# The third-ranked expert shares its pass with the smallest one, the fourth gets 64 places, and the second projection runs by token group

## The chip, the cores and the metric

The kernel runs on one core of one Trainium2 chip. The metric is the device time of one execution in microseconds (us): the median of several runs, lower is better. Before the change three runs took 1704.73, 1709.39 and 1717.74 us.

## The reference, cut to what matters

Two groups of 128 tokens of width 1024 (a prompt and a sample) go through two layers with shared weights. Layer 0 is a bidirectional mLSTM with a dense SwiGLU. Layer 1 is a Conformer convolution module, whose second pointwise projection is 1024 x 1024, followed by a top-2-of-8 mixture of experts:

```python
def conv_mixer(h, w_pw1, w_dw, b_dw, norm_g, w_pw2):
    ...
    u = jax.nn.silu(rmsnorm(u, norm_g))
    return u @ w_pw2                       # the "second projection"

def swiglu(t, w1, w2):                     # D_FF = 3584
    u = t @ w1
    return (jax.nn.silu(u[..., :D_FF]) * u[..., D_FF:]) @ w2

def moe_ffn(h, w_router, w1, w2):          # 8 experts, top 2
    logits = (t @ w_router).astype(jnp.float32)
    top_v, top_i = lax.top_k(logits, TOP_K)
    probs = jax.nn.softmax(top_v, axis=-1)
    ...
    for e in range(N_EXPERTS):
        out = out + combine[:, e:e + 1] * swiglu(t, w1[e], w2[e])
```

Everything is float32. The 256 tokens make 512 choices of an expert, and only the chosen tokens of an expert have to be computed.

## The kernel before, in words

**Weights and ring.** SP streams all weights through a ring of 7 slots (`loaded` says that a slot is filled). One expert is 28 stages of 1.5 MB, each of 6 rows of 512 columns; 168 rows in all, seen as 21 blocks of 8: gate and up of the first 512 hidden columns, then gate, up and the second layer's rows of the columns before, in turn, and a last block of second-layer rows.

**Two ways to multiply.** A full pass serves 128 token places. ACT copies three rows (a "cut") into a rounded high part `w_hi` (L1003, L1059), DVE subtracts to get the low part `w_lo` (L1532, L1667), and PE makes three products of 128x512 per row (L1805 to L1807). Four cut buffers stand between them. A raw row serves 64 places instead: PE takes the float32 row as it lies in the ring, in two halves that write the two halves of a bank's partitions (L2159). No engine prepares it, but its slot stays taken until PE has used it (`halves_used`).

**Order of the experts.** DVE ranks the experts by tokens (expert 0 is always rank 0 and starts before the routing is known). Expert 0 and ranks 2, 3 and 4 get ordinary full passes of 128 places, one after another. Rank 1 comes last: a full pass for 128 places, a raw "side" pass over its own stages for 64 more, and beside it, block by block, ranks 5, 6 and 7 raw with 64 places each. Tokens that don't fit go to further ordinary passes (`OVER`), each of which loads its expert once more.

**Order of the loads.** In ordinary passes SP waits for `split_ready`, that is until DVE has split what lay in the slot. In the last pass `STREAM` sets the order; rank 1 has 2 slots, the raw experts share 5, and nearly every load waits for `halves_used`. SP works strictly in order: a load that waits holds back all behind it.

**Tokens.** POOL reads the next pass's token rows into `xi`; PE turns them (`gather`, L2146; `xs_turn`, L2215), ACT and DVE make `hg_hi` and `hg_lo`. At the end of the first mixer POOL has also zeroed the buffers `xg` and `yg`, one 512 KB store per step (L646, L649); ACT waits for all of these (`xg_zeroed`) before it starts on the mixer's output projection (L908).

**Second projection.** `down` takes each weight row for both token groups in turn (L1973). DVE then adds group 0 and group 1 to the residual (L1430, L1432), ACT and POOL make the norm, PE turns both groups (`norm_turn`, L1764), ACT and DVE write `hT` (L735, L740, L1218), and PE starts the router (L2102).

## Time and profile before

| | us |
|---|---|
| runs (three) | 1704.73, 1709.39, 1717.74 |
| median | 1709.39 |
| profiled execution: its own time | 1714.98 |
| profiled execution: span | 1713.3 |
| busy PE, DVE, ACT in the span | 1613.8, 1045.7, 770.1 |
| HBM read, over the span | 503.30 MB, 303 GB/s |

The span runs from the first to the last instruction of the profiled execution. A busy PE is not PE at its peak, since matmuls overlap; the distance from one start to the next is what a matmul costs. The first product of expert 0 starts at 761.85 us, the last raw block ends at 1684.86 us, so that the experts take 923 us of the span. The 224 expert loads of 1.5 MB are the 8 x 28 stages of 8 experts, each loaded once.

### The profile page before, as it was taken

The numbers are of one execution on the slowest core, as the hardware profiler recorded it, in microseconds if no ns is written. First come the engines' busy times: TensorE is split into PE (matmuls) and PEld (weight loads), VectorE is DVE, ScalarE is ACT, GpSimd is POOL, SyncE is SP. The second block draws the span as 40 slices with busy tenths as digits, with TensorE's granted clock in tenths as the row PEclk, the third lists the DMA queues.
The fourth block names the chain that finished last, engine by engine and source line by source line (L and its number), as shares of the span: only waits on it lengthen the run. The fifth ranks groups of instructions, "written<-read, shape, count | busy, mean of one in ns | idle before, by whom it ended". The sixth has DMA issues, their size and how long they took to land.

```text
span 1713.3 us, 25102 instructions
## 1 busy us (share of the span) xinstructions
PE 1613.8 (94%) x9902; PEld 1286.3 (75%) x9902; DVE 1045.7 (61%) x1366; ACT 770.1 (45%) x901; POOL 55.0 (3%) x99
## 2 busy tenths in 40 slices
PE   5999998899999899979999999999989999999993
PEld 3788886799999677558888888888867676666662
DVE  1677674565555398369999999999932333223223
ACT  2444444433333322257777777777722222222220
POOL 0011110000000000010000000000000000000001
PEclk8899999999999999989999999999999999999996
DMA  9476769545554755349999999999788999999994
GB/s 396 176 262 254 258 248 354 203 148 184 185 185 148 293 198 222 122 147 385 373 385 376 378 376 379 376 388 371 307 330 365 400 411 416 405 414 409 399 390 148
DMA packets 58724, 520.94 MB, mean 304 GB/s; under 512 B 6789, under 2 KB 7941, under 8 KB 14469
## 3 DMA queue, kind: packets, MB, share of 16 engines
q1 hardware_dynamic: 50400, 495.35, 73.5%
q0 software_dynamic: 4528, 16.26, 2.6%
q10 hardware_dynamic: 3700, 7.97, 1.3%
q8 instruction: 70, 1.15, 0.3%
q14 instruction: 26, 0.20, 0.0%
HBM read 503.30 MB, written 16.26 MB: 303 GB/s over the span
## 4 chain that ended last, share of the span: by engine, by line
PE 81%; DMA 8%; DVE 5%; ACT 3%; issue 2%; POOL 0%; DVEq 0%; SPq 0%; ACTq 0%; POOLq 0%
PE ps L1805 19%; PE ps L1807 18%; PE ps L1806 18%; PE ps L2159 11%; DMA ring<-moe 6%; PE ps L2081 3%; PE ps L1973 2%; DMA ring<-mix 2%; PE ps L1738 2%; PE ps L2071 1%; DVE w_lo L1667 1%; ACT w_hi L1059 1%; PE ps L1845 1%; DVE w_lo L1532 1%; PE ps L2237 1%
## 5 line engine op out<-in xcount | busy, mean ns | idle before, releaser
L1532 DVE TENSOR_TENSOR w_lo<-ring,w_hi 128x1536 fp32r<-128x1536 f32 x224 | 388.4, 1756 | 32.8 <-ACT w_hi L1003 32.4
L1003 ACT ACTIVATE w_hi<-ring 128x1536 fp32r<-128x1536 f32 x224 | 334.4, 1495 | 102.9 <-PE ps L1807 98.5
L1805 PE MATMUL ps<-w_hi,hg 128*128 128x512 f32 x624 | 249.6, 400 | 16.7 <-DVE w_lo L1667 7.9
L1667 DVE TENSOR_TENSOR w_lo<-ring,w_hi 128x1536 fp32r<-128x1536 f32 x56 | 96.7, 1756 | 266.5 <-ACT w_hi L1059 266.5
L1806 PE MATMUL ps<-w_lo,hg 128*128 128x512 f32 x624 | 245.9, 394 | 0.0
L1807 PE MATMUL ps<-w_hi,hg 128*128 128x512 f32 x560 | 220.7, 394 | 0.0
L1059 ACT ACTIVATE w_hi<-ring 128x1536 fp32r<-128x1536 f32 x56 | 81.1, 1481 | 224.8 <-DMA ring<-moe 222.1
L1807 PE MATMUL ps<-w_hi,hid 128*128 128x512 f32 x456 | 178.4, 391 | 0.0
L1805 PE MATMUL ps<-w_hi,hid 128*128 128x512 f32 x392 | 154.8, 395 | 1.9 <-DVE hid L1642 1.3
L1805 PEld LDWEIGHTS ps<-w_hi,hg 128*128 128x128 f32 x624 | 118.8, 190 | 47.4 <-DVE w_lo L1667 11.9
L1806 PE MATMUL ps<-w_lo,hid 128*128 128x512 f32 x392 | 153.1, 391 | 0.0
L1806 PEld LDWEIGHTS ps<-w_lo,hg 128*128 128x128 f32 x624 | 118.8, 190 | 23.9
L1805 PE MATMUL ps<-hg,w_hi 128*128 128x256 f32 x448 | 127.4, 284 | 5.8 <-ACT gate_b L748 5.8
L1438 DVE TENSOR_TENSOR w_lo<-ring,w_hi 128x1536 fp32r<-128x1536 f32 x56 | 96.2, 1756 | 58.8 <-ACT w_hi L930 58.8
L1807 PE MATMUL ps<-hg,w_lo 128*128 128x256 f32 x448 | 127.3, 284 | 0.0
L2159 PE MATMUL ps<-ring,xn 128*64 128x256 f32 x1120 | 124.2, 380 | 0.6 <-ACT so L1078 0.6
L1807 PEld LDWEIGHTS ps<-w_hi,hg 128*128 128x128 f32 x560 | 106.3, 190 | 22.6
L930 ACT ACTIVATE w_hi<-ring 128x1536 fp32r<-128x1536 f32 x56 | 80.7, 1485 | 68.7 <-PE ps L1807 68.7
L2159 PEld LDWEIGHTS ps<-ring,xn 128*64 128x64 f32 x1120 | 80.6, 137 | 40.4 <-issue 1.9
L2159 PE MATMUL ps<-ring,xs_a 128*64 128x256 f32 x896 | 100.2, 381 | 0.0
L1807 PEld LDWEIGHTS ps<-w_hi,hid 128*128 128x128 f32 x456 | 85.9, 188 | 18.5
L1805 PE MATMUL ps<-ring_r 128*128 128x256 f32 x336 | 98.0, 292 | 0.0
(309 smaller groups left out, 2541.8 us busy)
## 6 DMA issues: line engine op xcount, KB each, us to landing
ring<-moe SPq DMA_DIRECT2D x224, 1536.0 KB, 8.8
ring<-mix SPq DMA_DIRECT2D x92, 1024.0 KB, 6.3
ring<-ff SPq DMA_DIRECT2D x28, 1536.0 KB, 6.8
xg<-work POOLq DMA_DIRECT2D x10, 512.0 KB, 4.4
yg<-so ACTq DMA_DIRECT2D x6, 512.0 KB, 8.5
so<-xg POOLq DMA_DIRECT2D x6, 512.0 KB, 7.5
work<-c POOLq DMA_DIRECT2D x8, 257.0 KB, 4.5
c_out<-work ACTq DMA_DIRECT2D x8, 257.0 KB, 5.8
```

The costliest lines, as they stand in the source:

```text
L930: act.activation(w_hi[:, (2 * c + j) % W_BUFS, :], ring[:, slot(n), j * CUT * ROW:(j + 1) * CUT * ROW], ACT.Copy).then_inc(hi_ready, 1)
L1003: act.activation(w_hi[:, s % W_BUFS, :], ring[:, sl, s % 2 * CUT * ROW:(s % 2 + 1) * CUT * ROW], ACT.Copy).then_inc(hi_ready, 1)
L1059: act.activation(w_hi[:, s % W_BUFS, :], ring[:, sl, s % 2 * CUT * ROW:(s % 2 + 1) * CUT * ROW], ACT.Copy).then_inc(hi_ready, 1)
L1438: TT(w_lo[:, n % W_BUFS, :], ring[:, slot(ST_FF + c), j * CUT * ROW:(j + 1) * CUT * ROW], w_hi[:, n % W_BUFS, :].bitcast(f32), ALU.subtrac ...
L1532: TT(w_lo[:, s % W_BUFS, :], ring[:, slot(ST_MOE + s // 2), s % 2 * CUT * ROW:(s % 2 + 1) * CUT * ROW], w_hi[:, s % W_BUFS, :].bitcast(f32 ...
L1667: TT(w_lo[:, s % W_BUFS, :], ring[:, sl, s % 2 * CUT * ROW:(s % 2 + 1) * CUT * ROW], w_hi[:, s % W_BUFS, :].bitcast(f32), ALU.subtract).th ...
L1738: ins = pe.matmul(ps[32 * j:32 * j + 32, MODB, :], silu_c[:, k, :], w[:, j * ADA_COLS:(j + 1) * ADA_COLS], start=(k == 0), stop=(k == KD - 1))
L1805: pe.matmul(out, a_hi, b_hi, start=start, stop=False)
L1806: pe.matmul(out, a_hi, b_lo, start=False, stop=False)
L1807: return pe.matmul(out, a_lo, b_hi, start=False, stop=stop)
L2081: ins = pe.matmul(ps[:, UB + s % 2, j * T:(j + 1) * T], w[:, (j * KD + k) * P:(j * KD + k + 1) * P], hT[:, k, :], start=(k == 0), stop=(k ...
L2159: ins = pe.matmul(ps[h * SIDE:(h + 1) * SIDE, bank, col * n:(col + 1) * n], tokens_64, w[:, h * n:(h + 1) * n], start=start, stop=stop)
```

## The change

It does six things.

1. Rank 2 alone keeps an ordinary pass beside expert 0 (`MIDS = 1`). Rank 3 becomes "mid" of a new pass `pair_expert`: a full pass whose 21 blocks alternate with the raw blocks of rank 7, the smallest.
2. Rank 4 has 64 places and goes raw beside rank 1, with ranks 5 and 6. The last pass keeps its shape: one full, one side, three raw.
3. In the new pass mid has 4 slots, freed when a stage is split, and the raw expert 3 slots, freed when PE has used a stage. `PAIR_STREAM` sets the order of the loads.
4. In the last pass the first hidden copy (ACT) and its low part (DVE) come ahead of the splitting of the next block.
5. `second_projection` does all of group 0, then group 1; group 0's residual starts after its half, and PE turns group 0 between the last two stages of group 1.
6. `xg` and `yg` have one block more each and fewer that need no zeros: 16 stores of zeros in the mixer's 16 steps, where there were 13.

```diff
-OVER = (2 * G * P - 1) // (P + 1)
+OVER = 4
-MIDS = EXPERTS - 2 - SMALLS
+MIDS = 1
-BIG_RANK, MID_RANK, SMALL_RANK = 1, 2, 2 + MIDS
+BIG_RANK, MID_RANK, PAIR_RANK, SMALL_RANK = 1, 2, 3, 4
+PAIR = SMALLS
-XG_BLOCKS, YG_BLOCKS = ITEMS + 3, ITEMS + 4
-YG_ZERO = ORDINARY + 4
+XG_BLOCKS, YG_BLOCKS = ITEMS + 5, ITEMS + 6
+YG_ZERO = ORDINARY + 5
...
-HALVES = []
+HALVES = [(PAIR, _m) for _m in range(BLOCKS)]
...
+PAIR_STREAM = []
+for _m in range(BLOCKS):
+    for _w in ("mid", PAIR):
+        PAIR_STREAM += [(_w, st) for st in range(_m * KD // PER, (_m * KD + KD - 1) // PER + 1) if (_w, st) not in PAIR_STREAM]
+MID_SLOTS = 4
+PAIR_SLOTS = SLOTS - MID_SLOTS
...
@@ sync @@
+            for w, st in PAIR_STREAM:
+                k, turn = pair_place(w, st)
+                if turn == 0:
+                    sp.wait_ge(split_ready, loads * CUTS + (mid_cuts + 2 * (k - SLOTS + 1)))
+                elif w == "mid":
+                    sp.wait_ge(split_ready, loads * CUTS + (mid_cuts + 2 * (st - MID_SLOTS + 1)))
+                else:
+                    sp.wait_ge(halves_used, halves_done(PAIR, ((st - PAIR_SLOTS) * PER + PER - 1) // KD))
+                expert_stage(None, experts[w] * FC + st, k)
...
@@ scalar, new pass @@
+            def pair_expert(i):
+                big_high(i, 0, cuts_before(0), True)
                 xs_copy(0)
                 last_output(i)
                 for m in range(BLOCKS):
...
                     if kind == "up":
                         act.wait_ge(u_done, i * GROUPS + (FC + q + 1))
                         act.activation(th, ps[:, BIG_GATE, :], ACT.Tanh, scale=0.5).then_inc(e_done, 1)
+                    if m in SIDE_TURN:
+                        turn = SIDE_TURN.index(m)
+                        act.wait_ge(hid_turned, i * GROUPS + (turn + 1))
+                        act.activation(hid_hi[:, turn % 2, :], ps[:, PAIR_TURN, :], ACT.Copy).then_inc(hid_hi_ready, 1)
+                        small_hid_copy(PAIR, turn)
+                    if m < LAST:
+                        big_high(i, cuts_before(m), cuts_before(m + 1), True)
+                    if kind == "up":
+                        small_tanh_of(PAIR, q)
...
+                hg_high(i + 1)
...
@@ scalar, last pass @@
+                    if m == BIG_TURN[0]:
+                        big_hid_copy(i, 0)
                     if m < LAST:
                         big_high(i, cuts_before(m), cuts_before(m + 1))
...
-                    if m == BIG_TURN[0]:
-                        big_hid_copy(i, 0)
...
@@ vector @@
-            residual(2, ST_PW2 + N_PW2, 0.5)
+            residual(2, ST_PW2 + N_PW2, 0.5, pw2_first)
...
+                    if m == BIG_TURN[0]:
+                        hid_low(i, 0, BIG_GATE)
                     if m < LAST:
                         big_low(i, cuts_before(m), cuts_before(m + 1))
...
@@ tensor @@
+            def second_projection():
+                for g in range(G):
+                    for s in range(N_PW2):
+                        w = arrived(ST_PW2 + s)
...
+                        if g == G - 1:
+                            ins.then_inc(stage_used, 1)
+                            if s == N_PW2 - 2:
+                                turn_group(3, 0)
+                        elif s == N_PW2 - 1:
+                            ins.then_inc(pw2_first, 1)
...
+            def pair_expert(i):
+                pe.wait_ge(hg_ready, i + 1)
+                for m in range(BLOCKS):
+                    for r in range(m * KD, m * KD + KD):
+                        kind, q, k, half = EXPERT_ROWS[r]
+                        if kind == "gate" and k == 0 and q >= 1:
+                            pe.wait_ge(act_done, i * GROUPS + (FC + q))
+                        expert_row(i, r, BIG_GATE, BIG_UP)
+                        if r == CUT - 1:
+                            xs_turn(0)
+                    if m in SIDE_TURN:
+                        hid_turn(i, SIDE_TURN.index(m), PAIR_TURN)
+                        small_turn(PAIR, SIDE_TURN.index(m))
+                    if m == LAST:
+                        gather(i + 1)
+                    small_block(i, PAIR, m)
...
-            big_expert(items)
+            pair_expert(items)
+            big_expert(items + 1)
```

Below, a name in brackets is the semaphore that an instruction waits for; L numbers of the changed kernel are its own.

SP before, where the ordinary loads end and the last pass's begin: rank numbers are read (L585), then the loads follow (L562).

```order
L585 TENSOR_LOAD plan
L585 ISA x2
L590 ISA
L562 ISA [waits split_ready]
L562 DMA ring<-moe 128x3072
L590 REGISTER_ALU
```

SP of the change, inside the new pass: stages 5, 6 and 7 of both experts (L591), in the order raw 5, mid 6, raw 6, mid 7, raw 7.

```order
L591 ISA [waits halves_used]
L591 DMA ring<-moe 128x3072
L622 REGISTER_ALU
L591 ISA [waits split_ready]
L591 DMA ring<-moe 128x3072
L591 ISA [waits halves_used]
L591 DMA ring<-moe 128x3072
L622 REGISTER_ALU
L591 ISA [waits split_ready]
L591 DMA ring<-moe 128x3072
L591 ISA [waits halves_used]
L591 DMA ring<-moe 128x3072
```

Loads that wait for DVE's split and loads that wait for PE's use now stand in one queue by turns.

PE at the end of the second projection, before:

```order
L1973 MATMUL ps<-ring,work 128x512 [waits zs_ready]
L1973 MATMUL ps<-ring,work 128x512 x3
L1958 MATMUL ps<-cst,mod 128x128 [waits mod_ready,gateb_ready]
L1958 MATMUL ps<-cst,mod 128x128 x15
L1764 MATMUL ps<-cst,xn 128x128 [waits xn0_ready]
L1764 MATMUL ps<-cst,xn 128x128 x7
L1764 MATMUL ps<-cst,xn 128x128 [waits xn1_ready]
L1764 MATMUL ps<-cst,xn 128x128 x7
L2102 MATMUL ps<-hT,wr 8x256 [waits hT2_ready,hT1_ready,hT0_ready]
```

and of the change:

```order
L2074 MATMUL ps<-ring,work 128x512 x3
L1862 MATMUL ps<-cst,xn 128x128 [waits xn0_ready]
L1862 MATMUL ps<-cst,xn 128x128 x7
L2074 MATMUL ps<-ring,work 128x512 [waits loaded0]
L2074 MATMUL ps<-ring,work 128x512 x3
L2059 MATMUL ps<-cst,mod 128x128 [waits mod_ready,gateb_ready]
L2059 MATMUL ps<-cst,mod 128x128 x15
L1862 MATMUL ps<-cst,xn 128x128 [waits xn1_ready]
L1862 MATMUL ps<-cst,xn 128x128 x7
L2209 MATMUL ps<-hT,wr 8x256 [waits hT2_ready,hT1_ready,hT0_ready]
```

The transposes of group 0 moved ahead of the last stage's matmuls of group 1.

ACT in the second block of the last pass, before (L1059 splits, L1097 copies the first hidden columns):

```order
L1114 ACTIVATE hT<-ps 128x512 [waits u_done]
L1078 ACTIVATE so<-ps 128x256 [waits small_turned]
L1065 ACTIVATE xn<-ps 128x1024 [waits xs_turned]
L1058 REGISTER_ALU [waits loaded2]
L1059 ACTIVATE w_hi<-ring 128x1536 [waits stage_used]
L1058 REGISTER_ALU
L1059 ACTIVATE w_hi<-ring 128x1536 [waits stage_used]
L1130 ACTIVATE so<-ps 128x256 [waits halves_used]
L1096 REGISTER_ALU
L1097 ACTIVATE hid<-ps 128x512 [waits hid_turned]
```

and of the change:

```order
L1187 ACTIVATE hT<-ps 128x512 [waits u_done]
L1127 ACTIVATE so<-ps 128x256 [waits small_turned]
L1113 ACTIVATE xn<-ps 128x1024 [waits small_y_stored,xs_turned]
L1168 REGISTER_ALU
L1169 ACTIVATE hid<-ps 128x512 [waits hid_turned]
L1103 REGISTER_ALU [waits loaded2]
L1104 ACTIVATE w_hi<-ring 128x1536 [waits stage_used]
L1103 REGISTER_ALU
L1104 ACTIVATE w_hi<-ring 128x1536 [waits stage_used]
L1205 ACTIVATE so<-ps 128x256 [waits halves_used]
```

The hidden copy no longer stands behind the two splits, which wait for a load.

## Rows read from the trace of the kernel before

**Rows 1.** windows: stretch, each engine busy (instructions), clock, DMA share, GB/s

```profile
265.00:270.00 5.00, 5.00 (x48) 2.14 (x48) 2.65 (x9) 0.51 (x2) 0.79 (x2) 1.00 1.02 428
...
1100.00:1150.00 50.00, 49.68 (x228) 40.75 (x227) 45.87 (x34) 39.06 (x31) 0.53 (x1) 1.00 0.97 379
...
1256.00:1266.00 10.00, 9.56 (x60) 6.96 (x58) 5.07 (x6) 4.47 (x6) 0.00 (x0) 1.00 1.01 429
```

**Rows 2.** waits of the DMA queue, 800-1200 and 1300-1650 us: total, times, longest

```profile
SPq L562 <- DVE w_lo L1532: 336.9, 94, 4.7
...
SPq L562 <- PE ps L2159: 293.8, 66, 12.9
```

**Rows 3.** timeline of ACT, ordinary passes: start, us, engine, line, operation

```profile
874.97 1.03 ACT L1019 ACTIVATE hg<-ps 128x1024 fp32r<-128x1024 f32 x1 [0.17 <-PE ps L2146]
...
1233.02 1.03 ACT L1019 ACTIVATE hg<-ps 128x1024 fp32r<-128x1024 f32 x1 [0.17 <-PE ps L2146]
```

**Rows 4.** timeline of PE, one block of the last pass and its raw blocks

```profile
1347.64 0.50 PE L1805 MATMUL ps<-w_hi,hg 128*128 128x512 f32 x1
...
1353.22 0.38 PE L2223 MATMUL ps<-cst,hT 128*128 128x128 f32 x2
1353.53 10.58 PE L2159 MATMUL ps<-ring,xs_a 128*64 128x256 f32 x96
1363.94 3.62 PE L2159 MATMUL ps<-ring,so 128*64 128x256 f32 x32
```

**Rows 5.** chain that ended last, in the last pass: start, us, what

```profile
1251.27 6.67 DMA ring<-moe
...
1357.39 8.25 DMA ring<-moe
...
1365.74 1.49 ACT w_hi L1059
...
1367.26 1.77 DVE w_lo L1667
```

**Rows 6.** DMA issues, 200-275, 850-1200, 1300-1680 us: KB each, median us to landing

```profile
yg<-work POOLq DMA_DIRECT2D x3, 512.0 KB, 4.5
...
so<-xg POOLq DMA_DIRECT2D x3, 512.0 KB, 9.1
...
ring<-moe SPq DMA_DIRECT2D x94, 1536.0 KB, 11.8
```

**Rows 7.** timeline of ACT and PE, start of the last pass

```profile
1277.74 2.86 ACT L1059 ACTIVATE w_hi<-ring 128x1536 fp32r<-128x1536 f32 x2 [11.18 <-DMA ring<-moe]
...
1284.12 0.50 PE L1805 MATMUL ps<-w_hi,hg 128*128 128x512 f32 x1 [3.92 <-DVE hid L1642]
...
1285.25 0.63 PE L1805 MATMUL ps<-w_hi,hg 128*128 128x512 f32 x1
...
1287.81 0.46 PE L1805 MATMUL ps<-w_hi,hg 128*128 128x512 f32 x1
```

**Rows 8.** chain at the second projection

```profile
699.81 27.48 PE ps L1973 x64
...
735.30 1.13 PE ps L1764 x4
...
740.90 5.30 PE ps L2102 x16
```

**Rows 9.** timelines of DVE and ACT behind it, for the second token group

```profile
729.85 1.28 DVE L1430 SCALAR_TENSOR_TENSOR gate_b<-gate_b,ps 128x512 f32<-128x512 f32 x2
...
735.06 0.75 DVE L1209 TENSOR_SCALAR xn<-x,rstd 128x1024 f32<-128x1024 f32 x1 [1.41 <-POOL rstd L628]
...
739.21 1.54 ACT L740 ACTIVATE hT<-ps,mod,scl 128x128 f32<-128x128 f32 x4
```

**Rows 10.** timelines of POOL and ACT, end of the mixer

```profile
268.18 0.57 POOL L641 TENSOR_TENSOR small<-mean,half 128x1 f32<-128x1 f32 x1
...
271.62 0.63 ACT L908 ACTIVATE hg<-so 128x512 fp32r<-128x512 f32 x1 [0.42 <-DVE so L1309]
```

More of the change, by code:

```diff
@@ L240, in in_place_earlier, with pair_place, order_of @@
     return halves_done(w, (st * PER + PER - 1) // KD)
+PAIR_STREAM = []
+for _m in range(BLOCKS):
+    for _w in ("mid", PAIR):
+        PAIR_STREAM += [(_w, st) for st in range(_m * KD // PER, (_m * KD + KD - 1) // PER + 1) if (_w, st) not in PAIR_STREAM]
+assert len(PAIR_STREAM) == 2 * FC
+MID_SLOTS = 4
+PAIR_SLOTS = SLOTS - MID_SLOTS
+def pair_place(who, st):
+    return (st % MID_SLOTS, st // MID_SLOTS) if who == "mid" else (MID_SLOTS + st % PAIR_SLOTS, st // PAIR_SLOTS)
+PAIR_LOADS = [sum(pair_place(_w, _s)[0] == _k for _w, _s in PAIR_STREAM) for _k in range(SLOTS)]
+PAIR_END = [next((_w, _s) for _w, _s in reversed(PAIR_STREAM) if pair_place(_w, _s)[0] == _k) for _k in range(SLOTS)]
+def order_of(j):
+    return 0 if j == PAIR else j + 1
 def cuts_before(m):
@@ L437, in mlstm_conformer_kernel @@
         XS_A, XS_B = 2, 6
+        PAIR_TURN, PAIR_UP = 3, 7
+        small_up = [SMALL_UP] * SMALLS + [PAIR_UP]
         TAPB = 5
@@ L588, in _ @@
                 earlier = in_place_earlier(w, st)
-                if earlier is None:
-                    sp.wait_ge(split_ready, loads * CUTS + (FF_CUTS + CUTS + 2 * (k - SLOTS + 1)))
+                if earlier is not None:
+                    sp.wait_ge(halves_used, earlier)
+                elif PAIR_END[k][0] == "mid":
+                    sp.wait_ge(split_ready, loads * CUTS + (mid_cuts + 2 * (PAIR_END[k][1] + 1)))
                 else:
-                    sp.wait_ge(halves_used, earlier)
+                    sp.wait_ge(halves_used, halves_done(PAIR, (PAIR_END[k][1] * PER + PER - 1) // KD))
                 expert_stage(None, experts[w] * FC + st, k)
-            rows = sp.snap((loads + 3) * P)
+            rows = sp.snap((loads + 4) * P)
             sp.wait_ge(side_y_ready, 1)
@@ L1049, in expert, with big_high @@
                         expert_high(i, s)
-            def big_high(i, first, end):
+            def big_high(i, first, end, pair=False):
                 for s in range(first, end):
-                    k, turn = place_of("big", s // 2)
+                    k, turn = pair_place("mid", s // 2) if pair else place_of("big", s // 2)
                     sl = slot(ST_MOE + k)
                     if s % 2 == 0:
-                        act.wait_ge(loaded[sl], i * (16 * FC // SLOTS) + 16 * ((ST_MOE + k) // SLOTS + turn + 1))
+                        before = 4 * i + turn if pair else 4 * (i - 1) + PAIR_LOADS[k] + turn
+                        act.wait_ge(loaded[sl], before * 16 + 16 * ((ST_MOE + k) // SLOTS + 1))
                     act.wait_ge(stage_used, i * CUTS + (ST_MOE + s - W_BUFS + 1))
@@ L1573, in _ @@
             TS(is_big, rank, float(BIG_RANK), None, ALU.is_equal)
+            TS(is_pair, rank, float(PAIR_RANK), None, ALU.is_equal)
             link(TS(is_small, rank, float(SMALL_RANK), None, ALU.is_ge))
@@ L1660, in expert, with big_low @@
                         expert_low(i, s)
-            def big_low(i, first, end):
+            def big_low(i, first, end, pair=False):
                 for s in range(first, end):
-                    sl = slot(ST_MOE + place_of("big", s // 2)[0])
+                    sl = slot(ST_MOE + (pair_place("mid", s // 2) if pair else place_of("big", s // 2))[0])
                     dve.wait_ge(hi_ready, i * CUTS + (FF_CUTS + s + 1))
@@ L2161, in side, with raw_row @@
                 return ins
-            def raw_row(who, r):
-                k, _ = place_of(who, r // PER)
-                return ring[:, slot(ST_MOE + k), r % PER * ROW:(r % PER + 1) * ROW]
+            def raw_row(r):
+                return ring[:, slot(ST_MOE + place_of("big", r // PER)[0]), r % PER * ROW:(r % PER + 1) * ROW]
             def side_block(b):
@@ L2174, in side_block @@
                             pe.wait_ge(side_hid_ready, q + 1)
-                        ins = side(SIDE_Y, half, side_hid[:, q % 2, k % 2, k // 2, :], raw_row("big", r),
+                        ins = side(SIDE_Y, half, side_hid[:, q % 2, k % 2, k // 2, :], raw_row(r),
                                    (q, k, half) == (0, 0, 0), (q, k, half) == (GROUPS - 1, GC - 1, 1))
@@ L2204, in small_block @@
                         if kind == "gate" and k == 0:
-                            pe.wait_ge(xs_ready, 1 if j == 0 else 2)
-                            if j or q:
-                                pe.wait_ge(small_hid_ready, j * GROUPS + q)
-                        ins = side(SMALL_UP, int(kind == "up"), small_x[j][:, k, :], raw_row(j, r), k == 0, k == KD - 1)
+                            pe.wait_ge(xs_ready, [2, 3, 3, 1][j])
+                            if first + q >= 1:
+                                pe.wait_ge(small_hid_ready, first + q)
+                        ins = side(small_up[j], int(kind == "up"), small_x[j][:, k, :], raw, k == 0, k == KD - 1)
                 ins.then_inc(halves_used, 1)
```

213 lines of the change are left out of this document (127 added, 86 removed).

## The prediction

> **What bounds the kernel now.** I read the windows first, then the DMA queue's waits, then timelines and chain where the change works. In the ordinary passes PE is busy without a gap at full clock (2.4 GHz) while the DMA engines move 379 GB/s; in the last pass they reach 429 [rows 1]. The queue's waits tell which side gives way: in ordinary passes SP waits for DVE's splits, which wait for PE's buffers, so these passes are PE's; in the last pass every wait is for raw blocks that PE has yet to finish [rows 2], so there PE and the loads run in a loop. One ordinary pass takes (1233.02 - 874.97) / 3 = 119.35 us, from one token copy to the next [rows 3]. At 429 GB/s its 28 loads of 1.573 MB would take 28 x 3.67 = 102.7 us: an ordinary pass leaves the memory idle for a seventh of its time. A pass with raw blocks fills that gap, and this is where the change can gain.
>
> **Two ordinary passes become one pair pass: -238.7 us.** Ranks 3 and 4 lose 2 x 119.35. Rank 4's work isn't gone: it takes the raw place that rank 7 leaves in the last pass, whose shape stays, so the last pass keeps its time but for its start (below).
>
> **The pair pass: +210.0 us.** Its price comes from the last pass, where both kinds of block stand in the trace. Eight full rows take from 1347.64 to 1353.22, 5.58 us; three raw blocks (32 records each) take from 1353.53 to 1363.94, 3.47 us each; two transposes take 0.31, 0.155 each [rows 4]. Three blocks of the pair pass, a group, are 3 x 9.05 + 6 transposes = 28.1 us of PE. Their eight loads are 8 x 3.67 = 29.3 us of memory at 429 GB/s [rows 1]. So memory bounds, by 4%.
>
> The queue's order adds a loop. A raw stage waits for PE's last use of the raw stage three before; counted through the stream, of each group four loads (raw 5, mid 6, raw 6, mid 7, and so on by fours) are let go together at the end of the group, three at the end of the next block, one at the end of the one after. Mid 6 could go earlier, since its slot has long been split, but stands behind raw 5. From a nearly idle queue the first load lands after 6.67 us [rows 5], the second 3.67 later, at 10.3; ACT takes 1.49 and DVE 1.77 for its first cut [rows 5], so it is split at 13.6. PE wants it one block and four rows after the release, at 9.05 + 4 x 0.70 = 11.8. It stands for 1.8 us once in a group. A group then takes 29.9 us, just over the memory's 29.3. The first group finds its slots filled (the ordinary pass before frees all seven) and takes 28.1 + 8 transposes of tokens, 1.2. The pass: 29.3 + 6 x 29.9 + 1.2 for the next gather = 209.9, say 210.0. Bounds: without any stall 28.1 a group, 199; if the first load takes the chain's other 8.25 [rows 5], 31.5 a group, 219.5. I take 6.67, because eight loads leave the queue nearly empty at the end of a group.
>
> Nothing else of the new pass binds. In 28.1 us ACT has eight cuts of 1.49 and DVE eight of 1.77, 12 and 14 us, and small copies. PE's bank of the gate products is free when DVE has read it; that lies under the 3.47 us raw block behind every up block.
>
> **Start of the last pass: -4.9 us.** PE stood 3.92 us for DVE's low part of the first hidden columns, which sat behind two splits that waited for a load; the clock then fell to 1.2 GHz, and products started (1287.81 - 1285.25) / 6 = 0.43 apart instead of 5.58 / 24 = 0.23 [rows 4, 7]; nine of these make 1.8 us. The copy now goes first. What is late next is the load itself: it came at 1277.74, split 3.3 later at 1281.0, and PE, free at 1284.12 - 3.92 = 1280.2, has two more rows already split, 1.4 us. So all 5.7 is gained. On the other side the gather now comes just before the last raw block: 3.47 us must cover the token copy 1.03 [rows 3], one cut's 1.49 and its split's 1.77, 4.3 in all; PE waits 0.8. Bounds: 0 (another wait takes its place) and 5.7.
>
> **Second projection: -2.6 us.** All matmuls take 27.48 us, group 0 half of it, 13.7, and group 0's residual, norm and copy took 735.30 - 727.29 = 8.0 us [rows 8]. Three stages of group 1 take 10.3, so its tokens are there when PE wants to turn them, with 2.3 us to spare. Group 1's matmuls end 8 transposes later than before, 1.2, so its residual starts at 728.5 instead of 729.85 [rows 9]: 1.3 earlier. Its norm is done at 735.81 - 1.3 = 734.5; eight transposes at 1.13 for four [rows 8], 2.3, and four copies, 1.54 [rows 9], bring the router to 738.3 instead of 740.90 [rows 8]. Before, these copies stood behind eight of group 0 on ACT. Bounds: 1.3 and 4.
>
> **Zeroing: +4.5 us.** This is the hidden cost. The last store of zeros now follows the last root of the mixer on POOL, at 268.18 + 0.57 = 268.75, and ACT, which starts the output projection at 271.62 [rows 10], waits for all stores. Queued behind ACT's wait are the projection's high parts, then DVE, then PE. Such a store landed after 4.5 us in this stretch and a transfer of its size after 9.1 while expert loads saturated the memory [rows 6], and here it moves 428 GB/s [rows 1]: ACT starts at 273.25 to 277.85, 1.6 to 6.2 later. I take 4.5, nearer the saturated end.
> The Trainium skill (DMA: Bandwidth & Descriptors, section Queues, rings and completion order) says that each DMA engine takes packets from its queues by turns, so that the store wouldn't queue behind SP's loads. By that, an estimate: half the rate for 0.52 MB is 1.2 us more than the quiet 4.5, a delay of 2.8, and a sum 1.7 lower. The 9.1 speaks against that.
>
> **At nothing:** three more small operations in the routing on DVE, ahead of expert 0's low part: ACT's token copy of 1.03 us [rows 3], for which DVE waits there, covers them (uncovered, under half a microsecond by their size). Two more number reads on SP lie in its waits. Expert 0's later ring stages come up to 10 us later, but 30 us before use.
>
> **Sum.** -238.7 + 210.0 - 4.9 - 2.6 + 4.5 = -31.7 us. The profiled execution took 1714.98 (span 1713.3 and 1.7 around it), 5.6 above the median of its three runs; it becomes 1683.3, the median 1709.39 becomes 1677.7, in round numbers 1678.
>
> **Rivals.**
> - *Loads land late.* Over the last pass the median load took 11.8 us [rows 6]. If the first of each release does so here, mid's second load is split at 11.8 + 3.67 + 3.26 = 18.7, PE stands 6.9, a group takes 35.0, the pass 240.5, the whole 1708: no change. For it: one queue in strict order. Against: in the last pass more loads stand in the queue. 0.17.
> - *Slower: late loads and a falling clock.* A stand of 3.92 us brought the clock to 1.2 GHz [rows 7]; one of 6.9 in each group would too, and cost 1.8 more: 36.8 a group, 251.3, the whole 1719. It decides from a group of 35.2 us, where the change begins to lose; 0.05, a fifth of it over 1%.
> - *Rank 4 doesn't fit.* Then the change does not what it says: the overflow runs an ordinary pass with its own loads, 119.35 more, 1797. The reference's router on its inputs gives expert 0 31 tokens and the others 165, 77, 69, 60, 54, 43, 13: 60 of 64 places. 0.02.
> - *Array shapes.* The pair pass changes 42 times between full products and half-width ones. If each change cost what the first product after a raw block took above the spacing, 0.50 - 0.23 = 0.27 [rows 4], it would be 11.3 us more: 1689. The 5.58 above begins with such a product, which speaks against counting it again. 0.04. The Trainium skill (TensorEngine Tiling (Array Packing), section Key Properties) has this rule: a change of tiling mode drains the array.
>
> **From these to the numbers.** The forecast has 0.72, and its time is the predicted one, 1678. Its own bounds: 28.1 a group and 1.6 for the zeros give 1664; 31.5 a group, 6.2 for the zeros and nothing gained at the last pass's start give 1694. To leave no more than 2 in 10 outside I go to 1697. A measurement tells about 1%, 17 us, from no change: faster by more 0.76 (forecast and array shapes), within it 0.21 (late loads, and the slower rival's nearer part), slower by more 0.03.
>
> **What would show it.** Hidden copies of the pair pass 29.9 us apart, PE standing some 1.8 us in each group for mid's split, memory busy throughout; the last pass's first stand gone; ACT's start of the output projection behind the last store of zeros; the router 3 us sooner after the projection. Wrong would be: groups over 32.5 us, a third token copy at ordinary distance, or a last pass that has grown.

## The result, and the profile after

| | us |
|---|---|
| predicted | 1678 (1664 to 1697) |
| measured, median of 19 runs | 1698.18 (1691.47 to 1706.66) |
| before, median of 19 runs | 1712.21 (1703.90 to 1719.67) |
| ratio to before, 95% interval | 0.9916 (0.9903 to 0.9928) |

The change makes the kernel 14 us faster where 31.7 were forecast, and the time lies above the range. The profiled execution took 1694.52 us (span 1692.8), 20.5 less than that of before. Some 6 us of these 20.5 are not the change's: the last root on POOL, which has only two of the added stores ahead of it, came at 262.33 instead of 268.18 [rows 10]. TensorE's granted clock was higher in the start of that execution (0.96 instead of 0.83 in the first 40 us, and the next 40 us below), and experiments 1, 3, 4 and 8, whose start is the same program, had that root at 267.2 to 268.8. The first row is before, the second after (stretch, busy time of PE, PEld, DVE, ACT, POOL, granted clock, DMA share, GB/s):

```profile
40.00:80.00 40.00, 37.05 (x197) 32.18 (x200) 23.26 (x51) 16.31 (x29) 2.76 (x5) 0.87 0.47 176
```
```profile
40.00:80.00 40.00, 37.05 (x225) 31.91 (x224) 28.04 (x64) 19.25 (x34) 2.77 (x5) 1.00 0.59 219
```

Without these 6 us the two profiles differ by 14.6, nearly as the medians do (14.0). Stretch by stretch, from the starts of the same instructions in both:

| stretch | before | after | difference | predicted |
|---|---|---|---|---|
| last root to ACT's start of the output projection | 3.44 | 11.68 | +8.2 | +4.5 |
| from there to the second projection | 428.2 | 427.8 | -0.4 | 0 |
| second projection to the router | 41.09 | 36.84 | -4.25 | -2.6 |
| router to expert 0's first product | 20.95 | 21.59 | +0.6 | 0 |
| two ordinary passes / the pair pass | 238.7 | 219.9 | -18.8 | -27.9 |
| last pass, first product to end of its last raw block | 443.9 | 443.9 | 0 | -5.7 |

(The prediction's 0.8 for a wait ahead of the last pass is counted in the pair pass here.) Four of these stretches follow, each beside the rows of before that it answers to.

**The store of zeros**, against [rows 10]: timelines of POOL and ACT, and the DMA issues of 262 to 275 us (KB each, us to landing).

```profile
262.33 0.57 POOL L683 TENSOR_TENSOR small<-mean,half 128x1 f32<-128x1 f32 x1
...
274.01 0.63 ACT L952 ACTIVATE hg<-so 128x512 fp32r<-128x512 f32 x1 [7.37 <-DMA yg<-work]
```
```profile
yg<-work POOLq DMA_DIRECT2D x1, 512.0 KB, 11.1
```

ACT stands for the last store, which takes 11.1 us to land.

**The pair pass**, against [rows 2 to 4]: PE's timeline of one block; ACT's hidden copies, one in each group; and the first product after each group's stand.

```profile
1061.39 0.50 PE L1906 MATMUL ps<-w_hi,hg 128*128 128x512 f32 x1
...
1067.06 3.67 PE L2266 MATMUL ps<-ring,xs_a 128*64 128x256 f32 x32
1070.66 0.50 PE L1906 MATMUL ps<-w_hi,hid 128*128 128x512 f32 x1
```
```profile
1048.41 0.60 ACT L1156 ACTIVATE hid<-ps 128x512 fp32r<-128x512 f32 x1 [3.71 <-PE ps L2347]
...
1110.39 0.60 ACT L1156 ACTIVATE hid<-ps 128x512 fp32r<-128x512 f32 x1 [3.70 <-PE ps L2347]
...
1143.36 0.60 ACT L1156 ACTIVATE hid<-ps 128x512 fp32r<-128x512 f32 x1 [5.31 <-PE ps L2347]
...
1205.88 0.60 ACT L1156 ACTIVATE hid<-ps 128x512 fp32r<-128x512 f32 x1 [5.29 <-PE ps L2347]
```
```profile
1075.68 0.50 PE L1906 MATMUL ps<-w_hi,hid 128*128 128x512 f32 x1 [2.00 <-DVE w_lo L1745]
...
1106.89 0.50 PE L1906 MATMUL ps<-w_hi,hid 128*128 128x512 f32 x1 [2.43 <-DVE w_lo L1745]
...
1138.25 0.50 PE L1906 MATMUL ps<-w_hi,hid 128*128 128x512 f32 x1 [2.60 <-DVE w_lo L1745]
...
1170.01 0.50 PE L1906 MATMUL ps<-w_hi,hid 128*128 128x512 f32 x1 [1.34 <-DVE w_lo L1745]
...
1200.80 0.70 PE L1906 MATMUL ps<-w_hi,hid 128*128 128x512 f32 x1 [1.95 <-DVE w_lo L1745]
```

A full block takes 5.67 us and its raw block 3.60, where [rows 4] gave 5.58 and 3.47. The five spacings of the copies make 1205.88 - 1048.41 = 157.5, 31.5 each on average (30.2 to 33.0) instead of 29.9. In each group PE stands once for DVE's split of mid, as the prediction had it. The waits of SP and PE in the pass (995 to 1215 us; total, times, longest) and the windows with the granted clock:

```profile
SPq L591 <- PE ps L2266: 171.2, 19, 15.7
```
```profile
PE ps L1906 <- DVE w_lo L1745: 11.8, 6, 2.6
```
```profile
1079.00:1138.00 59.00, 54.22 (x334) 38.35 (x332) 30.54 (x23) 26.08 (x24) 0.00 (x0) 1.00 0.98 404
...
1138.00:1145.00 7.00, 6.75 (x32) 5.06 (x34) 3.31 (x5) 1.69 (x4) 0.00 (x0) 0.76 1.02 431
1201.00:1204.00 3.00, 3.00 (x8) 2.35 (x8) 2.17 (x3) 0.00 (x0) 0.00 (x0) 0.50 1.05 446
```

For 171 of these 220 us the queue waits for raw blocks, the memory moves 404 GB/s between 1079 and 1138 and not the 428 of [rows 1], and behind two of the stands, at 1138 and 1201, the clock falls to its lower level.

**The start of the last pass**, against [rows 7]: PE's timeline.

```profile
1222.46 0.39 PE L1908 MATMUL ps<-w_hi,hg 128*128 128x512 f32 x1
1225.87 1.97 PE L2326 MATMUL ps<-cst,so 128*128 128x128 f32 x8 [3.03 <-DMA so<-xg]
1227.50 0.78 PE L1906 MATMUL ps<-w_hi,hg 128*128 128x512 f32 x1
...
1228.92 0.63 PE L1906 MATMUL ps<-w_hi,hg 128*128 128x512 f32 x1
...
1230.20 0.63 PE L1906 MATMUL ps<-w_hi,hg 128*128 128x512 f32 x1
```

The stand of 3.92 for DVE is gone, and a new one of 3.03 has come: `xs_turn(1)`, PE's turning of the side expert's tokens, waits for the read of them that POOL gives out. Behind it products start 0.43 us apart. From the pass's first product (1220.51) to its second hidden copy it takes 93.1 us; before, 92.6.

**The second projection**, against [rows 8]: the chain.

```profile
701.81 24.04 PE ps L2074 x56
725.85 0.87 PE ps L1862 x8
726.72 3.45 PE ps L2074 x8
...
735.81 1.16 PE ps L1862 x8
...
737.35 1.16 ACT hT L784 x3
...
738.65 6.02 PE ps L2209 x16
```

### The profile page after: what moved, and what is told of

Read it like the earlier page. It is cut to its first block, busy times and chain, and to the rows that moved or that the text cites. A ratio compares the mean times of both kernels' runs of the same rounds, so it can differ in the third digit from the quotient of the medians.

```text
span 1692.8 us, 25059 instructions
## 1 busy us (share of the span) xinstructions
PE 1577.8 (93%) x10056; PEld 1232.0 (73%) x10056; DVE 942.0 (56%) x1305; ACT 680.3 (40%) x845; POOL 55.5 (3%) x102
## 4 chain that ended last, share of the span: by engine, by line
PE 76%; DMA 13%; DVE 5%; ACT 3%; issue 1%; POOL 0%; SPq 0%; ACTq 0%; DVEq 0%; POOLq 0%
PE ps L1906 16%; PE ps L1907 15%; PE ps L1908 15%; PE ps L2266 14%; DMA ring<-moe 9%; PE ps L2187 3%; DMA ring<-mix 2%; DVE w_lo L1745 2%; PE ps L2074 2%; ACT w_hi L1104 2%; PE ps L2177 1%; PE ps L1837 1%; DMA so<-xg 1%; PE ps L1946 1%; PE ps L2347 1%
## 5 line engine op out<-in xcount | busy, mean ns | idle before, releaser
L1745 DVE TENSOR_TENSOR w_lo<-ring,w_hi 128x1536 fp32r<-128x1536 f32 x112 | 193.0, 1755 | 314.9 <-ACT w_hi L1104 314.8
L1104 ACT ACTIVATE w_hi<-ring 128x1536 fp32r<-128x1536 f32 x112 | 161.6, 1481 | 271.9 <-DMA ring<-moe 265.1
L1906 PE MATMUL ps<-w_hi,hg 128*128 128x512 f32 x512 | 207.9, 406 | 18.4 <-DVE w_lo L1523 9.2
L1907 PE MATMUL ps<-w_lo,hg 128*128 128x512 f32 x512 | 203.0, 396 | 0.0
L1606 DVE TENSOR_TENSOR w_lo<-ring,w_hi 128x1536 fp32r<-128x1536 f32 x112 | 194.2, 1755 | 15.6 <-ACT w_hi L1047 15.3
L1047 ACT ACTIVATE w_hi<-ring 128x1536 fp32r<-128x1536 f32 x112 | 167.1, 1495 | 51.1 <-PE ps L1908 49.1
L1908 PE MATMUL ps<-w_hi,hg 128*128 128x512 f32 x448 | 176.9, 395 | 0.0
L1908 PE MATMUL ps<-w_hi,hid 128*128 128x512 f32 x400 | 158.2, 395 | 0.0
L2266 PE MATMUL ps<-ring,xs_a 128*64 128x256 f32 x1344 | 151.6, 381 | 0.8 <-ACT so L1127 0.8
L1906 PE MATMUL ps<-w_hi,hid 128*128 128x512 f32 x336 | 135.4, 403 | 13.7 <-DVE w_lo L1745 13.0
L1906 PEld LDWEIGHTS ps<-w_hi,hg 128*128 128x128 f32 x512 | 98.1, 192 | 51.2 <-issue 16.6
L2266 PEld LDWEIGHTS ps<-ring,xs_a 128*64 128x64 f32 x1344 | 94.4, 137 | 52.2 <-issue 8.3
L1512 DVE TENSOR_TENSOR w_lo<-ring,w_hi 128x1536 fp32r<-128x1536 f32 x56 | 96.1, 1754 | 58.8 <-ACT w_hi L974 58.8
L1907 PEld LDWEIGHTS ps<-w_lo,hg 128*128 128x128 f32 x512 | 98.2, 192 | 19.2
L974 ACT ACTIVATE w_hi<-ring 128x1536 fp32r<-128x1536 f32 x56 | 80.5, 1483 | 68.7 <-PE ps L1908 68.7
L2266 PE MATMUL ps<-ring,so 128*64 128x256 f32 x896 | 101.8, 380 | 0.0
L1908 PEld LDWEIGHTS ps<-w_hi,hg 128*128 128x128 f32 x448 | 85.4, 191 | 18.4
## 6 DMA issues: line engine op xcount, KB each, us to landing
ring<-moe SPq DMA_DIRECT2D x224, 1536.0 KB, 10.3
```

The lines of the kernel that those rows point to most:

```text
L974: act.activation(w_hi[:, (2 * c + j) % W_BUFS, :], ring[:, slot(n), j * CUT * ROW:(j + 1) * CUT * ROW], ACT.Copy).then_inc(hi_ready, 1)
L1047: act.activation(w_hi[:, s % W_BUFS, :], ring[:, sl, s % 2 * CUT * ROW:(s % 2 + 1) * CUT * ROW], ACT.Copy).then_inc(hi_ready, 1)
L1104: act.activation(w_hi[:, s % W_BUFS, :], ring[:, sl, s % 2 * CUT * ROW:(s % 2 + 1) * CUT * ROW], ACT.Copy).then_inc(hi_ready, 1)
L1512: TT(w_lo[:, n % W_BUFS, :], ring[:, slot(ST_FF + c), j * CUT * ROW:(j + 1) * CUT * ROW], w_hi[:, n % W_BUFS, :].bitcast(f32), ALU.subtrac ...
L1606: TT(w_lo[:, s % W_BUFS, :], ring[:, slot(ST_MOE + s // 2), s % 2 * CUT * ROW:(s % 2 + 1) * CUT * ROW], w_hi[:, s % W_BUFS, :].bitcast(f32 ...
L1745: TT(w_lo[:, s % W_BUFS, :], ring[:, sl, s % 2 * CUT * ROW:(s % 2 + 1) * CUT * ROW], w_hi[:, s % W_BUFS, :].bitcast(f32), ALU.subtract).th ...
```

## Experiments

Each run gives a ratio to before with its 95% interval; the changed kernel's is 0.9916 (0.9903 to 0.9928).

**1. Four slots for the raw expert, three for mid.**

```diff
-MID_SLOTS = 4
+MID_SLOTS = 3
```

> The changed kernel with one number changed: mid gets three slots of the ring and the raw expert four, where they had four and three. Theory (the loop): in the changed kernel SP stands at the end of each group for the raw block that frees raw stage 5's slot, mid's stages wait behind it, the memory rests and PE then stands for mid's split. With four raw slots that load is let go a block of mid and a raw block, 9 us, sooner, and nothing is late. The spacing of the hidden copies falls from 31.5 us to the eight loads' own 8 x 3.67 = 29.3 or less, the pair pass from 219 to 203..207, the whole by 10 to 16 us against the changed kernel, a ratio to before of 0.982 to 0.986. Rival 1 (memory): over the pass the loads came at 397 GB/s; if that is what the memory gives beside the pass's other transfers, eight loads take 31.7 us in any order, the spacing stays at 31 to 32, and the ratio stays at 0.9916. Rival 2 (mid starves): with three slots mid's loads are let go later; PE stands longer for the split of mid, groups over 33 us, ratio 0.997 or more.

Measured: 1683.06, ratio 0.9835 (0.9806 to 0.9864). The pair pass takes 206.2 instead of 219.9. ACT's hidden copies, and SP's waits in the pass:

```profile
1080.64 0.60 ACT L1156 ACTIVATE hid<-ps 128x512 fp32r<-128x512 f32 x1 [4.73 <-PE ps L2347]
...
1109.11 0.60 ACT L1156 ACTIVATE hid<-ps 128x512 fp32r<-128x512 f32 x1 [4.73 <-PE ps L2347]
...
1167.72 0.60 ACT L1156 ACTIVATE hid<-ps 128x512 fp32r<-128x512 f32 x1 [3.71 <-PE ps L2347]
...
1197.22 0.60 ACT L1156 ACTIVATE hid<-ps 128x512 fp32r<-128x512 f32 x1 [3.71 <-PE ps L2347]
```
```profile
SPq L591 <- DVE w_lo L1745: 103.7, 21, 19.6
SPq L591 <- PE ps L2266: 74.4, 12, 8.5
```
```profile
1080.00:1138.00 58.00, 57.67 (x353) 41.65 (x352) 33.08 (x26) 26.03 (x24) 0.00 (x0) 1.00 1.01 425
```

The theory held and both rivals fell. Groups take 28.5 us while PE bounds them (no stand, full clock), and 29.5 later, where PE stands 0.3 to 0.8 us in each and the eight loads set the pace (29.5 / 8 = 3.69 each, at 425 GB/s). So 28.5 is PE's own price of a group, and 425 GB/s could be had.

**2. The zeros early.**

```diff
-                if it < XG_BLOCKS:
-                    ...
+                for n in range(min(2 * it, it + 3), min(2 * it + 2, it + 4, ZEROED)):
+                    ...
```

> The changed kernel with its 16 stores of zeros given out two to a step in the first three steps of the mixer, so that the last goes out at step 13 of 16, as in the kernel before. Theory (the last store): ACT's start of the output projection stood behind the landing of that store, 11.7 us behind the last root on POOL where before it was 3.4; it comes back to 3.4, and the whole gets 8 us shorter than the changed kernel: ratio to before 0.986 to 0.988. Rival (cover): the projection's start is also held by something else that was late (the head's state stores, or the loads of the projection), so that ACT starts 8 us earlier but PE does not; the second projection then still starts 428 us behind ACT's start plus what was gained, and the ratio stays at 0.9916. Rival 2: the early stores delay the states' loads at the start, and the gain is given back before the last root, which then comes later than at 262 us.

Measured: 1688.04, ratio 0.9868 (0.9838 to 0.9898). Timeline of ACT:

```profile
272.74 0.63 ACT L953 ACTIVATE hg<-so 128x512 fp32r<-128x512 f32 x1 [0.42 <-DVE so L1384]
```

ACT starts 3.8 us behind the last root (268.95), held by DVE as in [rows 10]. The 8 us are the store's; neither rival shows in the time. (The last root is later than the 262 us named in the second rival, but so it is in experiments 1, 3, 4 and 8, which keep the late stores.)

**3. A buffer of their own for the last pass's tokens.**

```diff
+            pool.wait_ge(yg_stored, items * 16 + 16)
+            pool.dma_start(y_sb, xg[bass.ds((items + 2) * P, P), :]).then_inc(xs_in, 16)
+            pool.wait_ge(xs_in, 32)
             pool.wait_ge(gathered, items + 2)
-            pool.dma_start(xi, xg[bass.ds((items + 2) * P, P), :]).then_inc(xs_in, 16)
-            pool.wait_ge(xs_turned, 2)
             pool.dma_start(xi, xg[bass.ds((items + 3) * P, P), :]).then_inc(xs_in, 16)
```

> The changed kernel, but the tokens for the side and small experts that PE turns after the third row of the last pass are read into a buffer of their own (y_sb, idle in that stretch) some 170 us earlier, instead of into xi behind the last gather. Theory (a new stand ate the gain): in the changed kernel PE stood 3.03 us for this load and the clock then fell, so that the 5.7 us won by the earlier hidden copy were lost again. The stand of 3.03 goes, and the slow products behind it (0.43 apart instead of 0.23, about nine of them, 1.8 us): the last pass, 443.9 us from its first product to its last raw block, falls to 438 to 440, ratio to before 0.988 to 0.9895. Rival (something else is late there): the split of the next rows or the loads set the first blocks' end, the stand moves to them, and the last pass stays at 443 to 444, ratio 0.9916.

Measured: 1693.72, ratio 0.9893 (0.9863 to 0.9922). Timeline of PE at the same place:

```profile
1226.41 0.40 PE L1909 MATMUL ps<-w_hi,hg 128*128 128x512 f32 x1
1226.65 1.04 PE L2327 MATMUL ps<-cst,so 128*128 128x128 f32 x8
1227.44 0.48 PE L1907 MATMUL ps<-w_hi,hg 128*128 128x512 f32 x1
```

The stand and the slow products are gone, and the pass took 439.0 to the start of its last raw product, where the changed kernel took 443.5. But the intervals of the two kernels overlap, and the pass took 439.2 in the profile of experiment 4, where nothing was done to it and PE stood even longer for these tokens:

```profile
1234.17 1.97 PE L2320 MATMUL ps<-cst,so 128*128 128x128 f32 x8 [4.19 <-DMA so<-xg]
```

That this stand sets the length of the pass is not shown by the time (experiments 9 and 10).

**4. The second projection as before.**

```diff
-                for g in range(G):
-                    for s in range(N_PW2):
+                for s in range(N_PW2):
+                    ...
+                        for g in range(G):
...
-            residual(2, ST_PW2 + N_PW2, 0.5, pw2_first)
+            residual(2, ST_PW2 + N_PW2, 0.5)
```

> The changed kernel with the second projection as in the kernel before: each weight row for both token groups in turn, group 0's residual only after all of it. Theory (the gain is the residual of group 0 beside the matmuls of group 1): from the projection's first matmul to the router's first 41.1 us again instead of 36.8, the whole 4.3 us longer than the changed kernel, ratio to before 0.993 to 0.995. Rival (the expert's loads or expert 0's start set the time behind): the router comes 4.3 later but expert 0's first product does not, ratio 0.9916.

Measured: 1698.39, ratio 0.9928 (0.9901 to 0.9955). From the projection to the router it takes 41.1 again, and of the 4.25 lost expert 0's first product gets 0.8 back. The chain:

```profile
706.55 27.48 PE ps L2073 x64
...
743.20 2.21 ACT hT L779 x7
```

The profile bears the theory out; the time is too coarse to tell 2 us from 4. ACT's copies of group 0 (L779), which stand in the chain here, are out of it in the changed kernel.

**5, 6, 7. The three edits together; with the first hidden copy put back; with an earlier gather.**

```diff
@@ 6, on ACT and DVE: behind the splits and the side expert's activation @@
-                    if m == BIG_TURN[0]:
-                        big_hid_copy(i, 0)
                     if m < LAST:
                         big_high(i, cuts_before(m), cuts_before(m + 1))
...
+                    if m == BIG_TURN[0]:
+                        big_hid_copy(i, 0)
@@ 7, on PE @@
+                        if r == LAST * KD + 1:
+                            gather(i + 1)
...
-                    if m == LAST:
-                        gather(i + 1)
```

> The changed kernel with the edits of the first three experiments together: four slots for the raw expert, the zeros early, the own buffer for the tokens of the last pass. Theory (three separate places): the gains add, 13.8 + 8.2 + 3.9 = 25.9 us, 1698.2 becomes 1672.3, ratio to before 0.975 to 0.979. Rival (the last pass is the loads' own): its loads come 3.69 us apart from about the tenth on, so a pass that starts earlier only waits for them earlier; the gain of the own buffer is then part of the others', ratio 0.979 to 0.981.

> The three edits together, but the first hidden copy of the last pass and its low part stand behind the splitting of the next block again, as in the kernel before. Theory (the early copy is worth what the prediction said once nothing else stands there): PE stands 3 to 4 us for DVE's low part again and the clock falls; the last pass is 4 to 6 us longer than with the three edits, ratio 0.0025 to 0.0035 above theirs. Rival (the loads set the time of the last pass): the stand comes back at that place, but from the second hidden copy on the times from the pass's first product are the same within 1 us, and the ratio is within 0.001 of that of the three edits.

> The three edits together, and the gather of the last pass's tokens is done six rows of mid earlier (after the second row of the last block instead of after its eighth). Theory: the token copy, the first cut and its split have 4.2 us more, and the stand ahead of the last pass's first product, 0.8 in the changed kernel and 1.7 with four raw slots, goes; the small experts' tokens are read as much earlier. Pair pass 1 to 2 us shorter, ratio about 0.001 below the three edits. Rival: what is late there is the load of the last pass's first stage, not the tokens: the stand stays.

Measured: 1674.74, ratio 0.9801 (0.9782 to 0.9821); 1680.07, 0.9827 (0.9803 to 0.9850); 1675.73, 0.9796 (0.9776 to 0.9817). The three together take 0.9801 / 0.9916 = 0.988 of the changed kernel's time, and experiments 7 and 9 can't be told apart from them; no version is faster. The gains don't add in full: the rival's figure came out, though the interval reaches down into the theory's. Without the early hidden copy PE stands 3.25 us for DVE's low part again and the clock falls, as foretold. The last pass took 441.4 instead of 438.1, 3.3 longer where the theory had 4 to 6; but the intervals overlap, and the kernel of 5 took 445.9 when it ran again (experiment 10), so that the worth of the early copy isn't shown. The earlier gather gains nothing: the last pass's first product still waits, in experiment 7 (first row) as in 5:

```profile
1204.64 0.50 PE L1908 MATMUL ps<-w_hi,hg 128*128 128x512 f32 x1 [1.80 <-DVE w_lo L1747]
```
```profile
1202.03 0.50 PE L1908 MATMUL ps<-w_hi,hg 128*128 128x512 f32 x1 [1.50 <-DVE w_lo L1747]
...
1224.71 0.50 PE L1908 MATMUL ps<-w_hi,hg 128*128 128x512 f32 x1 [2.59 <-DVE w_lo L1747]
```

The tokens were not what was late; the split of the first load is (the rival): in experiment 7 that load landed at 1201.20, the cut and the split behind it took 3.4 us. And 22.7 us on PE stands in experiment 5 for another split, 2.59.

**8. Mid ahead in the queue, slots as in the changed kernel.**

```diff
+for _k in range(5, 2 * FC, 8):
+    PAIR_STREAM[_k - 2:_k] = [PAIR_STREAM[_k - 1], PAIR_STREAM[_k - 2]]
+    PAIR_STREAM[_k:_k + 2] = [PAIR_STREAM[_k + 1], PAIR_STREAM[_k]]
```

> The changed kernel with its slots as they are (mid four, raw three), but in each group two of mid's loads are given out one place sooner, ahead of the raw load that waits for the end of the group. Theory (the queue's order): what made PE stand 2.1 us in each group, and the clock fall twice, was that mid's sixth stage stood in the queue behind a raw load whose slot came free late. With mid ahead the stand for the split goes; the raw loads, let go no sooner than before, now end last, once by less than 1 us; groups 29.5 to 30, the pair pass 209 to 212, ratio to before 0.986 to 0.988. Rival (the slots): the raw loads with three slots are late in any order; PE stands for them instead, groups stay at 31 or more, ratio 0.990 to 0.992.

Measured: 1688.10, ratio 0.9865 (0.9840 to 0.9890). The pair pass takes 207.9. ACT's hidden copies, and PE's longest wait in the pass:

```profile
1080.23 0.60 ACT L1159 ACTIVATE hid<-ps 128x512 fp32r<-128x512 f32 x1 [5.18 <-PE ps L2350]
...
1198.60 0.60 ACT L1159 ACTIVATE hid<-ps 128x512 fp32r<-128x512 f32 x1 [5.72 <-PE ps L2350]
```
```profile
PE ps L2269 <- DMA ring<-moe: 3.8, 5, 1.0
```

Groups of 29.6 ((1198.60 - 1080.23) / 4); PE no longer stands for mid's split, but for raw loads, by 0.8 once in a group, as foretold. With experiment 1 this shows the cause from two sides: a raw load whose slot came free late held back mid behind it.

**9, 10. With and without the own buffer, on one chip.** Experiment 10 is the kernel of 5 again; 9 has the edits of 1 and 2 alone.

> Two of the three edits (four slots for the raw expert, the zeros early), without the own buffer for the last pass's tokens, beside the kernel with all three on the same chip. Theory (the start of the last pass counts): its stand of 3 us and the fall of the clock come back, the last pass is 4 us longer, and the ratio is 0.002 to 0.003 above that of the three edits. Rival (the last pass's loads make up for it): the stand is there in the profile, but the ratio is within 0.001 of that of the three.

> The three edits once more, as the partner of the kernel without the own buffer. Theory: 0.978 to 0.981 of before, 0.002 to 0.003 below its partner. Rival: the same as its partner within 0.001.

Measured: 1676.11, ratio 0.9800 (0.9766 to 0.9833), without it; 1678.98, 0.9820 (0.9794 to 0.9845), with it. The theory fell: no gain can be seen, though in 9 the stand is back, as the rival had it too:

```profile
1211.21 1.40 PE L2327 MATMUL ps<-cst,so 128*128 128x128 f32 x8 [3.21 <-DMA so<-xg]
```

In the profiles, from the last pass's first product:

| kernel | to the second hidden copy | to the last raw block's end |
|---|---|---|
| before | 92.6 | 443.5 |
| changed; 1; 2; 4; 8; 9; 11 | 93.1; 94.0; 93.2; 93.2; 91.4; 92.5; 92.8 | 443.5; 442.3; 446.4; 439.2; 440.6; 442.3; 440.0 |
| own buffer: 3; 5; 7; 10 | 90.7; 89.7; 89.2; 93.0 | 439.0; 438.1; 440.3; 445.9 |
| own buffer, late hidden copy: 6 | 94.4 | 441.4 |

(The ends are starts of the last raw matmul, 0.4 short of the table above.) In every changed kernel without the buffer PE stands there for the tokens, 2.6 to 4.2 us, and the length of the pass doesn't follow it: 4.19 us stand in the pass of 439.2 (experiment 4), 3.96 in that of 446.4 (experiment 2). Three of the four profiles with the buffer and the early copy reach the second copy after 89.2 to 90.7 us, all those without the buffer after 91.4 to 94.0. In 10 the next thing late eats the gain: PE stands 2.56 us at the place where it stood 2.59 in experiment 5, but here the clock falls behind it, and products are 0.43 apart.

```profile
1225.03 0.79 PE L1908 MATMUL ps<-w_hi,hg 128*128 128x512 f32 x1 [2.56 <-DVE w_lo L1747]
...
1226.05 0.63 PE L1910 MATMUL ps<-w_hi,hg 128*128 128x512 f32 x1
1226.47 0.63 PE L1908 MATMUL ps<-w_hi,hg 128*128 128x512 f32 x1
```

Behind the second copy the pass varies by 7 us from profile to profile (345.9 to 353.2), more than this edit is worth.

**11. All zeros one step sooner.** Two stores in the first step, one in each of the next fourteen.

```diff
-                if it < XG_BLOCKS:
-                    ...
+                for n in range(min(2 * it, it + 1), min(it + 2, ZEROED)):
+                    ...
```

> The changed kernel with two stores of zeros in the mixer's first step and one in each of the next fourteen, so that all go one step sooner and only the last step has none. Theory (the last store alone, which stands behind the loads that SP gave out before it): a store of the step before landed 8.6 to 9.1 us after its issue at 259, at 268, ahead of ACT's start at 271.6. So one step is enough: ACT starts 3.4 to 4 us after the last root, and the whole is 8 us shorter, ratio 0.986 to 0.988. Rival (sixteen stores are too many for the queue, whatever the step): the last one lands later than at 272, and only a part of the 8 us comes back, ratio 0.989 to 0.992.

Measured: 1688.08, ratio 0.9878 (0.9847 to 0.9910). DMA issues of 255 to 262 us, and ACT's timeline:

```profile
yg<-work POOLq DMA_DIRECT2D x1, 512.0 KB, 9.4
```
```profile
273.48 0.63 ACT L953 ACTIVATE hg<-so 128x512 fp32r<-128x512 f32 x1 [0.42 <-DVE so L1384]
```

One step is enough: the last store takes 9.4 us and lands before ACT asks, and ACT starts 5.0 behind the last root (268.52), held by DVE and no longer by the store. That is 1 us more than the 3.4 to 4 foretold, and why isn't shown; the interval overlaps that of the changed kernel, so that here the profile bears the reading and not the time. The number of stores isn't the cost; the place of the last one is.

## Why the prediction was wrong, point by point

Of the 17.7 us missing (31.7 forecast, 14.0 measured), the profile places 17.0: 9.1 in the pair pass, 5.7 in the last pass, 3.7 at the zeros, 0.6 ahead of expert 0, less 1.7 more gained at the projection and 0.4 on the way there. The three large terms came out at or beyond their unfavourable bounds together: the pair pass at 219.9 (bound 219.5), the start of the last pass at 0 (bound 0), the zeros at 8.2 (bound 6.2). Besides, the base of three runs, 1709.39, lay 2.8 under the median of 19.

**The pair pass: right in what binds, too low in size.** "Mid 6 could go earlier, ... but stands behind raw 5" is what happened: experiment 8 moved it ahead and the stand went; experiment 1 let raw 5 go sooner and it nearly went too (0.3 to 0.8 in the later groups). The loop's own figures came close: of the four loads let go together ahead of the stand at 1075.68, the first, raw, was given out at 1061.65 and landed after 6.92 us, where 6.67 was taken, and the second, mid's, landed 3.67 behind it. Three sizes were off. Five spacings take 157.5 where 149.5 were forecast. PE's part is 28.5 a group (experiment 1) and not 28.1: 2.0. The idle times of the five rows above sum to 10.3; idle time is counted from a product's modelled end, 0.39 behind its start, where the next would have started after 0.23, so that each costs 0.16 more, 11.1 in all against 5 x 1.8 = 9.0: 2.1. And the clock fell behind two of them: 7.0 us at 0.76 and 3.0 at 0.50 cost 1.7 and 1.5, an estimate from the share of the clock that was missing. That is 7.3 of the 8.0 by which the spacings were missed. The falls stood in the prediction as part of the slower rival alone, tied to stands of 6.9 us; stands of 2.60 and 1.95 were enough.

**The first rival** (loads landing after 11.8 us) was the wrong picture: late loads are late because others stand before them in the queue, and a group took 31.5, not 35.0. The bound above, 219.5 by a landing of 8.25, is close to the measured pass, but by luck: that first load landed after 6.92, and longer stands, PE's own price and the clock made the rest.

**The start of the last pass: the step that failed outright.** "What is late next is the load itself ... So all 5.7 is gained." The first stand went as forecast. What was late next was another thing: POOL's read of the side expert's tokens, which waits until the gather has emptied `xi`. The prediction saw that the gather now comes just before the last raw block and counted the copy, the cut and the split behind it (0.8; measured 0.68), but not the DMA behind it on POOL's queue: issued at 1216.9, landed 9 us later, wanted 6 us later. PE stood 3.03 us for it, the clock fell behind it, and the second hidden copy came 93.1 us into the pass, where it had come after 92.6 before and was forecast 5.7 sooner. The prediction's lower bound allowed for "another wait", but not by name. Experiment 3 shows that the own buffer removes the stand; experiments 5 and 10 show that the next thing late then is a split. Up to the second copy three of the four profiles without the stand are 2 to 4 us ahead of the mean of the changed kernels with it (92.9), and no time here shows them. Why the whole pass stayed at 443.9 is open: the stand alone doesn't decide it (experiments 2 and 4), and the part behind the second copy varies by 7 us.

**The zeros: right place, bound too low.** The prediction's upper end was a landing of 9.1 from ordinary passes, where the memory moved 379 GB/s [rows 1] and not the 428 of this stretch; here it was 11.1. Five loads that SP had given out before the store were outstanding, and it landed behind three of them. The landing goes with how much is outstanding when the store is issued: the store of the step at 242 us had one load ahead of it and took 3.8, that at 253 three and took 9.1, the last one 11.1; in experiment 11 three again, 9.4. The rule in the Trainium skill (DMA: Bandwidth & Descriptors, section Queues, rings and completion order) is that an engine serves its queues by turns. The prediction's estimate by it, a delay of 2.8, is further off still from the measured 8.2. The rule itself isn't refuted by that: the store landed ahead of two loads that had been given out before it.

**The second projection: right, and more of it.** Group 0's residual lies under group 1's matmuls. Eight transposes took 1.16 where the prediction had doubled the 1.13 of four from [rows 8], and ACT has no copies of group 0 to make then (2.21 us of L779 in experiment 4's chain).

**At nothing: right** within 0.6. The array shapes' rival: alternating blocks cost (5.67 - 5.58) + (3.60 - 3.47) = 0.2 more a pair, 4.6 us in 21, where it had 11.3. That the change of shape makes these 4.6 isn't shown; they are contained in the 28.5.

## What to carry to other kernels

In a ring with one in-order queue, look for the load that waits longest for its slot and count what stands behind it: a slot moved from the buffer that frees early to the one that frees late was worth 14 us, and the order alone 9 (in the profiles' pair passes 13.7 and 12.0). When a step is moved later, follow each transfer that its end lets go, on every queue, to who wants it: here a gain forecast at 5 us met a read of 0.5 MB that the forecast had left out. A store that something waits for was cheap here only while few loads were outstanding ahead of it; one step sooner was enough.

## What was not expected of the hardware

The clock's fall isn't tied to a stand's length alone: in the changed kernel it stayed at full speed behind stands of 2.00 and 2.43 us and fell behind 2.60 and 1.95, and the same stand of 2.6 at the same place was followed by full speed in experiment 5 (the row below) and by the lower level in experiment 10.

```profile
1225.00:1231.00 6.00, 6.00 (x42) 4.52 (x43) 3.45 (x5) 1.90 (x3) 0.00 (x0) 1.00 1.01 432
```

The two falls in the pair pass cost some 1.7 and 1.5 us, and the last root of the mixer came anywhere from 262.3 to 269.0 us in the profiles, early where the granted clock of the first 80 us was high. Gains of 2 us have to be read from rows, not from medians.
